# Query norm and gated convolution in the mixer of a trunk layer: squares, norm weights, buffers and the order of one weight split

### Which function is being tuned?

```python
h = rmsnorm(x, mix_norm)
z = h @ w_in
gb, gc, xv, q, k, v, qi, ki, wi = jnp.split(z, SPLIT_POINTS, axis=-1)
u = gc * xv
up = jnp.concatenate([conv_prev.astype(u.dtype), u], axis=1)
conv = sum(up[:, j:j + T] * conv_w[j] for j in range(CONV_W))
conv_out = gb * conv
q = rope_partial(rmsnorm(q.reshape(B, T, N_HEADS, HEAD_DIM), q_norm), pos, ROT_DIM)  # 8 heads x 64, 16 rotated
k = rope_partial(rmsnorm(k.reshape(B, T, N_KV_HEADS, HEAD_DIM), k_norm), pos, ROT_DIM)
...
attn = dsa_attention(q, qi, wi, k_all, v_all, ki_all, pos, n_sel)   # top-k by the indexer's scores, then softmax
x = x + jnp.concatenate([conv_out, attn], axis=-1) @ w_out
```

### What does the change do?

ScalarE squares all query columns in one instruction, and VectorE only sums them. VectorE multiplies the query norm weight (`gn`) only into the 16 rotated columns of each head; the rest get it as the scale of ScalarE's copy of the turned queries, which also carries the factor -1/8. The convolution has two buffers in turn, whose second ones are the memory of `rotate`'s scratch, and GpSimd waits for `q_ready` ahead of its first convolution. The low part of the first convolution weight stands ahead of all nine top-k rounds instead of behind four.

```diff
+        conv_v, conv_b = (conv_v0, sqacc), (conv_b0, sq)
...
-            def turned_out(job, dst, n):
+            def turned_out(job, dst, n, scale=1.0):
...
-                copy(dst, src).then_inc(bank_free[bank(job)], 1)
+                copy(dst, src, scale=scale).then_inc(bank_free[bank(job)], 1)
...
                 tok_out(2, t)
+            act.wait_ge(tok_evac, NJ)
+            nc.scalar.activation(q_all[:, :], zq_flat, ACT.Square).then_inc(q_squared, 1)
             mixer_hi(U_CONV + 1)
...
-                turned_out(f"tq{t}", qt[:, :, t * P:(t + 1) * P] if t < 4 else qt_s, 4)
+                turned_out(f"tq{t}", qt[:, :, t * P:(t + 1) * P] if t < 4 else qt_s, 4, scale=qgain[:, 0:1])
...
+            def sum_squares(t):
+
+                ss = head_ss[:, 3 * TT + 8 * t:3 * TT + 8 * (t + 1)].unsqueeze(1)
+                dve.wait_ge(q_squared, 1)
+                link(dve.tensor_reduce(ss, q_all[:, 512 * t:512 * (t + 1)]
+                                       .rearrange("p (t n d) -> p t n d", t=1, n=8), AX.X, ALU.add))
...
-                link(dve.tensor_tensor(z, z, g.unsqueeze(1).unsqueeze(1).broadcast_to([P, TT, n, HD]), ALU.mult))
+                part = z[:, :, :, 0:g.shape[1]]
+                link(dve.tensor_tensor(part, part, g.unsqueeze(1).unsqueeze(1)
+                                       .broadcast_to([P, TT, n, g.shape[1]]), ALU.mult))
...
-                    if i:
-                        dve.wait_ge(conv_done, i)
+                    if i > 1:
+                        dve.wait_ge(conv_done, i - 1)
+                    elif i:
+                        dve.wait_ge(q_ready, 1)
...
-            link(dve.tensor_scalar(gn[:, 0, :], gn[:, 0, :], -HD ** -0.5, None, ALU.mult))
+            link(dve.tensor_scalar(qgain[:, :], sm[:, 36:37], sm[:, 37:38], sm[:, 38:39], ALU.mult, ALU.add))
+            link(dve.tensor_scalar(qgain[:, :], qgain[:, :], -HD ** -0.5, None, ALU.mult))
...
-            top_rounds(3, 4)
             mixer_lo(U_CONV)
-            top_rounds(3, 5)
+            top_rounds(3, 9)
...
-                    squares_of(heads8, 8, 3 * TT, b - 1, 1)
+                    sum_squares(b - 1)
...
-            head_scale(heads8, 8, 3 * TT, gn[:, 0, :], 3)
+            head_scale(heads8, 8, 3 * TT, gn[:, 0, 0:2 * ROT], 3)
...
+            pool.wait_ge(q_ready, 1)
             for i in range(4):
                 conv(i)
```

More of the change, by code:

```diff
@@ L94, in trunk @@
         rstd = sb("rstd", [P, TT])
-        sm = sb("sm", [P, 36])
+        sm = sb("sm", [P, 39])
+        qgain = sb("qgain", [P, 1])
         gn = sb("gn", [P, 3, HD])
@@ L129, in trunk @@
         conv_g = spare[:, 4 * TOK:5 * TOK]
-        conv_v = spare[:, 5 * TOK:6 * TOK]
+        conv_v0 = spare[:, 5 * TOK:6 * TOK]
         zkv = sb("zkv", [P, TT, 256])
@@ L141, in trunk @@
         rp = sb("rp", [P, 2, 512])
-        conv_b = sb("conv_b", [P, TOK])
+        conv_b0 = sb("conv_b", [P, TOK])
+        conv_v, conv_b = (conv_v0, sqacc), (conv_b0, sq)
         conv_u = sb("conv_u", [P, 2 + SEQ + NB * (NT + 2)])
@@ L233, in trunk @@
         head_rs_ready = sem("head_rs_ready")
+        q_squared = sem("q_squared")
         ki_ready = sem("ki_ready")
@@ L1620, in proj_out @@
                 elif part == 1:
-                    if i:
-                        dve.wait_ge(conv_done, i)
+                    if i > 1:
+                        dve.wait_ge(conv_done, i - 1)
+                    elif i:
+                        dve.wait_ge(q_ready, 1)
                     dve.wait_ge(proj_evac, b)
-                    dve.tensor_tensor(halves(conv_v[:, :]), src, halves(conv_g[:, :]), ALU.mult)\
+                    dve.tensor_tensor(halves(conv_v[i % 2][:, :]), src, halves(conv_g[:, :]), ALU.mult)\
                         .then_inc(proj_evac, 1)
                 else:
-                    dve.tensor_tensor(halves(conv_b[:, :]), src, halves(rbc[:, :]), ALU.mult)\
+                    dve.tensor_tensor(halves(conv_b[i % 2][:, :]), src, halves(rbc[:, :]), ALU.mult)\
                         .then_inc(proj_evac, 1)
@@ L1881, in conv @@
             def conv(i):
+                v, b = conv_v[i % 2], conv_b[i % 2]
                 link(pool.tensor_copy(u_samples[:, :, 0:2], cpast[:, i, :, :]))
                 pool.wait_ge(proj_evac, 3 * i + 2)
-                pool.tensor_tensor(conv_u[:, 2:2 + SEQ], conv_v[:, 0:SEQ], rbc[:, 0:SEQ], ALU.mult)
-                link(pool.tensor_tensor(u_samples[:, :, 2:], samples(conv_v[:, SEQ:TOK]),
+                pool.tensor_tensor(conv_u[:, 2:2 + SEQ], v[:, 0:SEQ], rbc[:, 0:SEQ], ALU.mult)
+                link(pool.tensor_tensor(u_samples[:, :, 2:], samples(v[:, SEQ:TOK]),
                                         samples(rbc[:, SEQ:TOK]), ALU.mult))
@@ L1890, in conv @@
                 for j in range(3):
-                    dst = conv_o[:, i, :] if j == 0 else conv_v[:, :]
+                    dst = conv_o[:, i, :] if j == 0 else v[:, :]
                     pool.tensor_scalar(dst[:, 0:SEQ], conv_u[:, j:j + SEQ], conv_w(i, j), 1.0, ALU.mult,
@@ L1896, in conv @@
                     if j:
-                        link(pool.tensor_tensor(conv_o[:, i, :], conv_o[:, i, :], conv_v[:, :], ALU.add))
+                        link(pool.tensor_tensor(conv_o[:, i, :], conv_o[:, i, :], v[:, :], ALU.add))
                 pool.wait_ge(proj_evac, 3 * i + 3)
-                pool.tensor_tensor(conv_o[:, i, :], conv_o[:, i, :], conv_b[:, :], ALU.mult)\
+                pool.tensor_tensor(conv_o[:, i, :], conv_o[:, i, :], b[:, :], ALU.mult)\
                     .then_inc(conv_done, 1)
+            pool.wait_ge(q_ready, 1)
             for i in range(4):
@@ L1926, in tables, with q_columns @@
     return np.concatenate([np.eye(P, dtype=np.float32), cos, sin, same_t, spread, same_b, other], axis=1)
+def q_columns():
+    turned = (np.arange(P) % HD < 2 * ROT).astype(np.float32)
+    return np.stack([1.0 - turned, turned], axis=1)
 def bf_tables():
@@ L1974, in lay_out @@
         "wout": w_o.reshape(4, P, 16 * P),
-        "small": np.concatenate([norms, conv_w], axis=1),
+        "small": np.concatenate([norms, conv_w, np.tile(gains[0], 2)[:, None], q_columns()], axis=1),
         "gains": np.broadcast_to(gains[None], (P, 3, HD)),
```

### What did one profiled run look like?

One profiled execution on the slowest core, in us unless ns is written; L12 is line 12 of the kernel. 1 busy time (PEld: TensorE's weight loads), 2 busy tenths in 40 slices (PEclk: granted clock), 3 DMA queues, 4 the chain that ended last, 5 costly groups with the idle time before them and its releaser, 6 DMA issues.

```text
span 1248.2 us, 20666 instructions
## 1 busy us (share of the span) xinstructions
PE 1205.1 (97%) x7992; PEld 1158.9 (93%) x7992; DVE 806.3 (65%) x1030; ACT 483.5 (39%) x716; POOL 327.9 (26%) x238
## 2 busy tenths in 40 slices
PE   8989999999999999989899899998999999999998
PEld 8989999999999999857899679998999999999998
DVE  4898777876335442377998844769877777733533
ACT  5344444444324333341122453424444444423321
POOL 4235444451000102003663000412545454100000
PEclk9989999999999999999899999999999999999999
DMA  6111212122332233100311021320122222133222
GB/s 243 68 35 68 101 67 101 69 99 67 110 126 69 67 109 120 68 34 35 135 68 35 1 62 43 144 102 34 68 81 88 93 75 101 51 117 119 77 75 101
DMA packets 24069, 103.83 MB, mean 83 GB/s; under 512 B 3536, under 2 KB 4944, under 8 KB 16592
## 3 DMA queue, kind: packets, MB, share of 16 engines
q1 hardware_dynamic: 23136, 99.28, 22.6%
q10 hardware_dynamic: 880, 3.82, 1.0%
HBM read 96.99 MB, written 6.10 MB: 83 GB/s over the span
## 4 chain that ended last, share of the span: by engine, by line
PE 80%; DVE 12%; ACT 3%; issue 2%; POOL 1%; DMA 1%; ACTq 0%; DVEq 0%; POOLq 0%
PE ps L488 12%; PE ps L490 12%; PE ps L492 12%; PE ps L526 11%; PE ps L528 11%; PE ps L527 11%; PE ps L479 2%; PE ps L481 2%; PE ps L480 2%; PE ps L689 2%; DVE wl L1390 1%; PE ps L812 1%; DVE wl L1285 1%; POOL sqacc L1828 1%; DVE xs L1377 1%
## 5 line engine op out<-in xcount | busy, mean ns | idle before, releaser
L932 ACT ACTIVATE wh<-raw 128x1024 fp32r<-128x1024 f32 (+3 forms) x185 | 191.4, 1036 | 390.2 <-PE ps L492 280.1
L526 PE MATMUL ps<-xs,wh 128*128 128x320 f32 x720 | 224.7, 312 | 12.7 <-issue 9.1
L527 PE MATMUL ps<-xs,wh 128*128 128x320 f32 x720 | 224.1, 311 | 0.0
L528 PE MATMUL ps<-xs,wl 128*128 128x320 f32 x720 | 224.0, 311 | 0.0
L1285 DVE TENSOR_TENSOR wl<-raw,wh 128x1024 fp32r<-128x1024 f32 (+2 forms) x65 | 104.4, 1606 | 181.8 <-ACT wh L932 181.8
L488 PE MATMUL ps<-xs,wh 128*128 128x320 f32 x704 | 160.5, 309 | 1.5 <-DVE xs L1459 1.5
L490 PE MATMUL ps<-xs,wh 128*128 128x320 f32 x704 | 160.5, 309 | 0.0
L492 PE MATMUL ps<-xs,wl 128*128 128x320 f32 x704 | 160.3, 309 | 0.0
L1390 DVE TENSOR_TENSOR wl<-raw,wh 128x1024 fp32r<-128x1024 f32 (+1 forms) x108 | 147.3, 1365 | 7.9 <-ACT wh L932 5.9
L526 PEld LDWEIGHTS ps<-xs,wh 128*128 128x128 f32 x720 | 136.3, 189 | 14.5 <-issue 10.0
L488 PE MATMUL ps<-xh,wh 128*128 128x320 f32 x576 | 139.5, 324 | 6.2 <-DVE wl L1285 4.3
(11 more groups left out here) (202 smaller groups left out, 2041.4 us busy)
## 6 DMA issues: line engine op xcount, KB each, us to landing
raw<-gu SPq DMA_DIRECT2D x43, 1024.0 KB, 4.8
raw<-dn SPq DMA_DIRECT2D x44, 512.0 KB, 3.3
raw<-wconv SPq DMA_DIRECT2D x6, 1024.0 KB, 4.8
raw<-wout SPq DMA_DIRECT2D x4, 1024.0 KB, 4.8
raw<-wtok SPq DMA_DIRECT2D x4, 840.0 KB, 4.4
x<-xt SPq DMA_DIRECT2D x8, 320.0 KB, 3.7
x_keep<-x SPq DMA_DIRECT2D x8, 320.0 KB, 2.2
x<-x_keep SPq DMA_DIRECT2D x8, 320.0 KB, 3.8
```

What stands on the lines that cost most here:

```text
L526: pe.matmul(out, ah, bh, start=first, stop=False, skip_group_check=True)
L527: pe.matmul(out, ah, bl, start=False, stop=False, skip_group_check=True)
L528: return pe.matmul(out, al, bh, start=False, stop=last, skip_group_check=True)
L932: return nc.scalar.activation(out, in_, ACT.Copy, scale=scale)
```

### How long did it take before?

| what | value |
|---|---|
| median of 3 runs | 1250.52 us (1247.56 to 1251.45) |
| the profiled execution | 1250.03 us, span 1248.2 us |
| busy: PE, DVE, ACT, POOL | 97%, 65%, 39%, 26% |
| last matmul of the token columns starts | 551.91 us, takes 0.39 |
| ScalarE's high part of the first convolution weight | from 546.67 us, takes 1.92 |
| VectorE's low part of it | from 554.25 us, takes 2.30 |
| four top-k rounds of tile 3 ahead of it | from 548.18 us, 1.52 each |
| key squares, their sums, the mean | 0.82, 0.82, 0.17 us |
| ScalarE idle behind its high part of the second convolution weight | 30.61 us |
| GpSimd's first convolution starts | 594.86 us |
| GpSimd idle ahead of its 2nd, 3rd, 4th convolution | 8.90, 9.65, 19.64 us |

### Faster or slower?

Run time stayed within half a per cent, down by 0.42%.

The changed kernel takes 1243.53 us in the median of 20 runs (1241.39 to 1249.65), the kernel before 1249.97 us (1247.48 to 1251.81) in 20. The medians differ by 6.4 us. The ratio is 0.9958, with a 95% interval of 0.9946 to 0.9969, which stands for 5.2 us (3.9 to 6.8). The kernel is faster, but a difference of 1 us between two such figures is not resolved. The profiled execution of the changed kernel took 1241.63 us, with a span of 1239.8 us.

A forecast was written before the change was run, and what follows sets the result against it. TensorE was taken to set the time, through its waits and the slow clock after them. From 1250.5 us, 5.9 for the second wait and 1.1 for the first gave 1243.5 us, between 1238.5 and 1247.5.

The forecast's parts named there:

- The second wait: TensorE's 3.9 us wait for the queries' last rotation goes altogether, with the slow stretch behind it: 5.9 us less.
- The first wait: TensorE's 4.3 us wait for the first convolution weight's low part mostly moves to the sum over heads: 1.1 us less.
- The squares: The query squares on ScalarE fall into its idle 30.6 us and bring nothing to the end.
- the delay of the convolution: GpSimd's convolution starts some 12 us later, but its idle 8.9, 9.7 and 19.6 us take that up.
- The slower rival: Delay not taken up, GpSimd and VectorE slowing each other in top-k; TensorE waits 12 us: 1256.6 us, slower 0.03.

### Why was the prediction right, and where its terms were off?

**The time.** 1243.5 us was forecast and 1243.53 measured, faster as forecast. The main cause of the gain, 6.4 us by the medians and 5.2 (3.9 to 6.8) by the ratio, is the stretch of VectorE that ends in the rotated queries: its chain from the second projection taken out to `q_ready` fell from 21.3 us (593.89 to 615.2) to 13.6 us (594.38 to 608.0), so it now ends 3.7 us ahead of TensorE and the wait of 3.9 us, and the half clock behind it, are gone. What shortened it decisively is that GpSimd's first convolution no longer runs beside it. With that convolution alone put back the kernel took 1249.48 us, ratio 0.9995 (0.9984 to 1.0006) to the kernel before; with the full multiplication by the norm weight alone put back it kept the whole gain, 1241.90 us, ratio 0.9944 (0.9929 to 0.9959).

**The second wait, forecast as 5.9 us.** The forecast was that TensorE's wait for the rotated queries goes altogether, with the slow clock behind it. It did, and one piece of work seen in both traces shows 5.6 us. What each of the two causes gives to VectorE's chain was mis-sized: 3.1 us had been given to the shorter multiplication and 2.7 to GpSimd's absence. Without GpSimd the full multiplication takes 2.83 us and the quarter 0.82, so the shorter one is worth 2.0 us; the other 5.7 of the 7.7 us are GpSimd's. The chain with the convolution alone put back agrees: 19.4 us, 5.8 more than the 13.6. The forecast had counted two products of the rotation only, and missed that the key scaling (1.92 us before, 0.82 now) and 1.25 us of the 4.08 us multiplication were the same blocking. The Trainium skill, page "SBUF — State Buffer", section "Who interferes with whom", says that a VectorE instruction with two SBUF inputs contends with a GpSimd instruction that reads SBUF, and calls the contention an exclusive lock. By that rule the convolution's place is worth more than the forecast gave it, and the trace agrees: the products took 1.85 us beside GpSimd and 0.48 alone.

**The first wait, forecast to move and to give 1.1 us.** The forecast was that the low part of the first convolution weight comes in time, that TensorE then stands for over 4 us ahead of the sum over heads instead, and that 1.1 us are left. It moved as forecast: 4.3 us ahead of the first convolution projection became 4.5 us ahead of the sum over heads, since the nine rounds then stood in one piece ahead of the weighing of the samples. The weighing came 1.0 us earlier (566.83 against 567.40, the changed kernel's trace running 0.48 us late ahead of the change), as forecast, and the sum over heads started 2.6 us earlier (567.50 against 569.59). But when it closed, the gain was 0.0 and not 1.1 us: the half clock now falls on TensorE's first two rounds of the samples' loop and takes the 2.6 us back. This step of the sum failed. With the split and the squares put back the kernel took 1244.83 us, ratio 0.9953 (0.9938 to 0.9969). With three of the nine rounds moved into the loop, where VectorE idles, the wait was gone and the kernel took 1238.34 us, ratio 0.9922 (0.9902 to 0.9943).

**The squares and the delay of the convolution.** The squares on ScalarE brought nothing to the end, as forecast. The convolution starts 15 us later, not 12: it waits for the end of the rotation, and then its copy of the past inputs took 2.20 us, where it had taken 0.20. That copy ends with VectorE's next weight split, a product with two SBUF inputs, so it is the same blocking once more:

```profile
607.92 2.28 DVE L1290 TENSOR_TENSOR wl<-raw,wh 128x2048 fp32r<-128x2048 f32 x1
...
608.07 2.20 POOL L1900 COPY conv_u<-cpast 128x16 f32<-128x16 f32 x1 [17.45 <-DVE hid L1553]
```

GpSimd's idle time took the delay up: ahead of the second convolution it is gone, where it was 8.9 us, and it is 5.7 us ahead of the third convolution and 20.2 ahead of the fourth, where 9.7 and 19.6 were before. The slower rival, a wait for the last convolution, didn't come: the waits behind 640 us are the same in both kernels. The top-k rounds beside GpSimd still take 0.69 and 0.68 us a half.

**What the forecast left out.** TensorE's waits of up to 2.1 us between 680 and 760 us are in all kernels, but the clock falls behind them in one and not in the next. Between the two profiled executions that is 2.9 us in favour of the change, and it makes the span differ by 8.4 us where the medians differ by 6.4. The medians hold less of it than the traces: 6.4 less the 5.6 us of the query stretch is 0.8 us, and by the ratio (5.2 us) nothing is left over. The forecast gain was 7.0 us, from a time before of 1250.5; measured are 6.4 us, from 1249.97. The two misses in the sum, 1.1 us too much at the first wait and 0.3 too much at the second, were made up by differences of this size and by the lower time before. That the forecast was met to 0.1 us is therefore luck. That the clock moves medians too is likely, and not shown in its size. A kernel with TensorE busy 1.3 us longer and no new wait took 1247.18 us, 3.7 more than the changed kernel by the medians and 2.6 by the ratios. With the convolution put back alone, the one trace kept 3.4 us of the local gain, and the median none; which waits took them in the other executions no trace shows.

### What carries over to other kernels?

When the critical wait ends on a chain of VectorE operations with two SBUF inputs, look at what GpSimd does in that stretch before shortening the operations: the same shape at two durations in one trace is the sign, and moving GpSimd's work behind the chain can be worth more than cutting the chain. It may need a second buffer, so that the chain doesn't wait for the delayed work; here that was built in and not tested alone. A split or load moved ahead of a block of rounds helps only as far as the next thing that waits behind the block; put the rounds where the engine idles. And a local difference of some microseconds should be read from a piece of work seen in both traces, as spans, and probably medians too, carry the clock's answer to later waits.

### What did the runs show of the hardware?

- VectorE and GpSimd blocked each other in both directions. The 128x2560 product took 4.08 us beside GpSimd and 2.83 alone, the 128x320 one 1.85 and 0.48; GpSimd's 128x640 sum took 4.03 and 1.57, its 128x512 product 3.21 and 1.30, its copy of 128x16 values 2.20 and 0.20. VectorE's `MAX8` and `MATCH_REPLACE8` on 512 columns took 0.69 and 0.68 us in both cases.
- A wait of 3.9 to 4.5 us was followed by a fall of the clock in every trace that had one. One of 1.95 us ahead of the turned queries was not, and waits of 2.1 us between 680 and 760 us were in some kernels and not in others. The Trainium skill, page "TensorE: Matmul & The Clock Gate", section "What's actually happening", says that the hardware's watch on TensorE runs freely and is not reset when a kernel starts; no run here shows the watch itself.
- Twenty runs of the changed kernel lie between 1241.39 us at a mean clock of 0.990 and 1249.65 us at 0.985, more than the difference of the medians.
- ScalarE's copy of 128x512 out of PSUM took 0.60 us without and 0.69 us with a scale per partition.
